# A two-layer mixer and expert kernel: order of the opening (mean square, normalised state, first projection blocks)

### What does this kernel compute?

```
mod_p = silu(c_ctx) @ ada_w[i] + ada_b[i]        # context tokens; mod_s with c for latent tokens
sh1, sc1, g1, sh2, sc2, g2 = split(mod, 6)
h = rms_norm(x, norm1_g[i]) * (1 + sc1) + sh1    # rms_norm: x * rsqrt(mean(x*x) + EPS) * g
y, x, qkv, z, a_raw, b_raw = split(h @ ab_w_in)  # a_raw, b_raw: the 32 "tail" columns
qkv = silu(dwconv(qkv, ...)); xc = dwconv(x_br, ...)
g = -exp(a_log) * softplus(a_raw + dt_bias); beta = sigmoid(b_raw)
```

### What does the change do?

The mean square's matmuls go to PE after the fourth of the eight modulation units. VectorE normalises the state before it copies the last pair of units' rows, so that only scale and shift follow the modulation. The two first releases of `proj_read` are given by ScalarE before the norm instead of after the tail rows, so that blocks 0 and 1 may follow the tail projection directly. ScalarE's padded copies no longer wait for `group_start`; that wait, and the two gate weight loads behind it, go to its block 3. To allow this the padded tiles are placed ahead of the region that the tail's buffers share.

```diff
-        xc = tk(4 * T, 4, T)
         pad = [tk(390) for _ in range(2)]
+        tail_at = tk.at[0]
+        xc = tk(4 * T, 4, T)
...
-        tk.at[0] = shared
+        tk.at[0] = tail_at
         tw = tk(KD * P, KD, P)
...
             for i in range(ADA_FIRST):
                 ...
                 modulate(n, bank[i // 2][...], range(KD)).then_inc(free[n], 1)
+                if i == 3:
+                    mean_square(0)
             for n in range(4):
                 pe.wait_ge(mod_rows, n + 1)
                 turn_rows(...)
-            mean_square(0)
             pe.wait_ge(tail_loaded, 16)
...
+            act.sem_inc(proj_read, 2)
             norm(0)
             link(A(arow, v("arow"), ACT.Exp))
             act.wait_ge(tail_done, 1)
             ...
             link(A(tabs, tabs, ACT.Ln, bias=1.0))
-            act.sem_inc(proj_read, 2)
             with act.Fori(0, HG) as g:
-                act.wait_ge(group_start, g + 1)
-                load_gate_weights(0)
-                load_gate_weights(1)
                 for b in range(28):
                     ...
+                    if b == 3:
+                        act.wait_ge(group_start, g + 1)
+                        load_gate_weights(0)
+                        load_gate_weights(1)
...
+            def normalize(k):
+                return TT(normed[:, k, :], xT[:, k, :], rstd, ALU.mult).then_inc(normed_done, 1)
...
                 for k in range(KD):
-                    TT(normed[:, k, :], xT[:, k, :], rstd, ALU.mult).then_inc(normed_done, 1)
+                    if n:
+                        normalize(k)
                     if k - 1 in NORM_DVE:
                         affine(k - 1)
...
             for n in range(4):
                 i = 2 * n + 1
+                if n == 3:
+                    dve.wait_ge(rstd_done, 1)
+                    for k in range(KD):
+                        normalize(k)
                 dve.wait_ge(free[i % RING], 2 + i // RING)
                 V.tensor_copy(mrow[:, n * 512:(n + 1) * 512], bank[n][:]).then_inc(mod_rows, 1)
```

More of the change, by code:

```diff
@@ L262, in build @@
         shared = tk.at[0]
+        pad = [tk(390) for _ in range(2)]
+        tail_at = tk.at[0]
         xc = tk(4 * T, 4, T)
-        pad = [tk(390) for _ in range(2)]
         acc = tk(387)
@@ L608, in turn_rows @@
                 last.then_inc(mod_turned, 1)
[L610 to L616, removed]
             def wait_h(n, k):
@@ L641, in mean_square @@
                 last.then_inc(ms_done, 1)
-            mean_square(0)
+            for i in range(ADA_FIRST):
+                n = i % RING
+                pe.wait_ge(loaded[n], 16 * (1 + i // RING))
+                modulate(n, bank[i // 2][:, (i % 2) * 256:(i % 2) * 256 + 256], range(KD)).then_inc(free[n], 1)
+                if i == 3:
+                    mean_square(0)
+            for n in range(4):
+                pe.wait_ge(mod_rows, n + 1)
+                turn_rows(bank[7][:, 8 * n:8 * n + 8], mrow[:, 512 * n:512 * n + 512], 4)
             pe.wait_ge(tail_loaded, 16)
@@ L1294, in norm @@
                     for k in NORM_ACT:
-                        act.wait_ge(normed_done, 10 * n + k + 3)
+                        act.wait_ge(normed_done, 10 * n + k + 3 if n else KD + 2)
                         for q, t0, tn in SEGS:
@@ L1757, in norm @@
                 TS(gain, sc, 1.0, None, ALU.add).then_inc(normed_done, 1)
-                dve.wait_ge(normed_done, 10 * n + 1)
+                dve.wait_ge(normed_done, 10 * n + (1 if n else KD + 1))
                 TT(gain, gain, bc3(gn, 2), ALU.mult).then_inc(normed_done, 1)
@@ L1762, in affine @@
                 def affine(k):
-                    dve.wait_ge(normed_done, 10 * n + k + 3)
+                    dve.wait_ge(normed_done, 10 * n + k + 3 if n else KD + 2)
                     for q, t0, tn in SEGS:
```

### What did one profiled run look like?

The page is one execution under the profiler, slowest core; times in us unless marked ns, Lnnn a source line. Parts: engine busy times, 40 slices in busy tenths (PEclk is TensorE's granted clock), DMA queues, the critical chain, the costliest instruction groups (busy, mean ns, idle before and its releaser), DMA issues.

```text
span 1792.7 us, 19855 instructions
## 1 busy us (share of the span) xinstructions
PE 1569.7 (88%) x7352; PEld 931.4 (52%) x7352; DVE 525.9 (29%) x1292; ACT 471.9 (26%) x893; POOL 146.3 (8%) x188
## 2 busy tenths in 40 slices
PE   5798988979998897996999998499999879999974
PEld 3464566745556685545433333457776554333324
DVE  1657732335675232013000000263332330000002
ACT  1325532222454222022111111254331311111111
POOL 0000011200000111001000000103232010000001
PEclk8899966679998666997999999789999979999997
DMA  9121235232224463136699997600303557999962
GB/s 366 61 92 59 95 141 189 90 129 77 83 71 145 155 235 136 48 131 262 249 406 402 412 387 302 234 5 12 153 12 128 202 190 277 402 413 397 402 250 106
DMA packets 65334, 354.20 MB, mean 198 GB/s; under 512 B 7952, under 2 KB 8208, under 8 KB 28240
## 3 DMA queue, kind: packets, MB, share of 16 engines
q1 hardware_dynamic: 47888, 316.13, 45.0%
q10 hardware_dynamic: 13888, 24.13, 4.0%
q0 software_dynamic: 3456, 12.58, 1.9%
HBM read 331.30 MB, written 27.27 MB: 200 GB/s over the span
## 4 chain that ended last, share of the span: by engine, by line
PE 69%; DMA 10%; DVE 9%; ACT 5%; issue 4%; SPq 1%; ACTq 0%; POOL 0%; DVEq 0%; POOLq 0%
PE bank L721 9%; PE bank L962 8%; PE bank L980 5%; PE bank L1013 5%; PE bank L896 5%; DMA work<-ws 5%; DMA ring<-ws 4%; PE bank L1174 3%; PE bank L601 3%; PE bank L1025 3%; PE bank L1250 2%; PE bank L1185 2%; PE bank L607 2%; PE bank L950 2%; PE bank L826 1%
## 5 line engine op out<-in xcount | busy, mean ns | idle before, releaser
L721 PE MATMUL bank<-hT,ring 128*128 128x384 f32 x768 | 269.6, 509 | 16.6 <-issue 10.6
L721 PEld LDWEIGHTS bank<-hT,ring 128*128 128x128 f32 x768 | 150.5, 200 | 126.7 <-issue 26.8
L2195 DVE TENSOR_TENSOR work<-bank,work 128x512 f32<-128x512 f32 x12 | 8.3, 693 | 307.7 <-PE bank L962 307.7
L962 PE MATMUL bank<-work 128*128 128x512 f32 x192 | 91.5, 630 | 6.4 <-DMA work<-ws 6.1
L962 PE MATMUL bank<-ring,work 128*128 128x512 f32 x192 | 89.3, 618 | 8.5 <-DMA ring<-ws 8.5
L896 PE MATMUL bank<-mix,ring 128*128 128x384 f32 x256 | 85.0, 496 | 8.7 <-DVE mix L2065 8.7
L1174 PE MATMUL bank<-hT,ring 128*128 128x384 f32 x256 | 86.9, 500 | 2.0 <-ACT work L1579 1.4
L601 PE MATMUL bank<-ring,small 128*32 128x256 f32 x768 | 71.7, 529 | 18.1 <-DMA ring<-ws 18.1
L980 PE MATMUL bank<-work 128*64 128x512 f32 x320 | 75.5, 597 | 5.7 <-DMA work<-ws 5.7
L2197 DVE TENSOR_TENSOR work<-bank,work 64x512 f32<-64x512 f32 x20 | 13.7, 684 | 223.0 <-ACT work L1507 145.7
L896 PEld LDWEIGHTS bank<-mix,ring 128*128 128x128 f32 x256 | 49.6, 194 | 44.0 <-DVE mix L2065 9.3
(11 more groups left out here) (382 smaller groups left out, 2438.4 us busy)
## 6 DMA issues: line engine op xcount, KB each, us to landing
ring<-ws SPq DMA_DIRECT2D x192, 1024.0 KB, 8.9
work<-ws SPq DMA_DIRECT2D x96, 1024.0 KB, 14.0
y_slots<-work ACTq DMA_DIRECT2D x24, 256.0 KB, 5.9
x_slots<-s_gla SPq DMA_DIRECT2D x22, 256.0 KB, 6.9
work<-x_slots ACTq DMA_DIRECT2D x40, 128.0 KB, 6.8
y_slots<-work ACTq DMA_DIRECT2D x40, 128.0 KB, 7.7
work<-x_slots ACTq DMA_DIRECT2D x16, 256.0 KB, 8.0
work<-lruw_in ACTq DMA_DIRECT2D x8, 256.0 KB, 2.7
```

Of the source, the lines that this page charges most:

```text
L721: last = mm(bank[b % 2][:, 0:T], w[:, b % 2, k, :], hT[:, k, :], start=(k == 0), stop=(k == KD - 1))
L962: last = mm(bank[2 + kind][:], xg[p % 2][:, k, :], w[:, k % 4, :], start=(k == 0), stop=(k == KD - 1))
```

### What were the times without the change?

| | |
|---|---|
| time, median of 3 runs | 1793.92 us (1790.57 to 1795.79) |
| profiled execution: its time, its span | 1794.58 us, 1792.7 us |
| PE busy | 1569.7 us (88% of the span) |
| VectorE busy | 525.9 us (29%) |
| ScalarE busy | 471.9 us (26%) |
| mean granted TensorE clock | 0.885 of full speed |
| chain that ended last | PE 69%, DMA 10%, DVE 9%, ACT 5%, issue 4% |

### Did it help?

The kernel now needs 0.67% less time.

The changed kernel takes 1780.93 us (median of 6 runs, 1778.44 to 1783.12), the kernel before 1794.19 us (median of 6, 1786.29 to 1796.97). The ratio is 0.9933, with a 95% interval of 0.9915 to 0.9951: by this ratio about 12 us, between 9 and 15, are off the time. Its profiled execution took 1781.69 us, with a span of 1779.6 us.

What follows compares the result with a forecast made beforehand. Nothing at its limit where the change acts; the opening is one serial chain through PE, ScalarE and VectorE. Block 3 starting 9 to 12 us earlier, with perhaps 1 to 2 us of clock, gave 1782.5 us, between 1777 and 1788.

Steps and rivals of the forecast that it cites:

- Only modulation, gain and one scale-and-shift remain ahead of the tail, 1.5 us.: Between turned rows and tail projection, 11.0 us before, only modulation, gain and one scale-and-shift remain, estimated at 1.5 us.
- The squares delay the last units and eight normalised tiles delay the last copy, so the turned rows end 0.5 to 4 us later.: In the opening, 6.93 us of squares and eight tiles at 0.5 us each make the turned rows end 0.5 to 4 us later.
- Blocks 0 and 1 lose their 3.81 us wait by the early release, but the norm sum behind block 2 holds PE until the first convolution has been run.: Behind the tail, the 3.81 us wait goes, but block 2's norm sum holds PE for the first convolution, awaiting VectorE's tail rows.
- The hand-off from VectorE's tail rows by way of ScalarE's copy to the first convolution, 3.09 us, goes away.: The 3.09 us hand-off before the first convolution goes; convolution starts 8.5 to 12 us earlier, block 3 9 to 12 us earlier.
- PE with shorter pauses may gain 1 to 2 us of clock.: PE running with shorter pauses may add 1 to 2 us by a higher clock.
- The lead stays, and group 1, the second pass of the projection loop, adds nothing.: From block 3 on the chain is as before and the gain should stay; nothing expected in group 1.
- A lower clock in later stages eats the gain, 18 us for each hundredth: Busy PE gets a lower clock in later stages; a hundredth costs near 18 us, giving about 1800 us; slower, chance 0.03.

### Why was the prediction right?

The main cause of the measured 12 us: the sum of squares, with ScalarE's reciprocal root behind it, left the serial chain of the opening. Before, both stood between the turned modulation rows and the tail projection; after, they run while the weight units of the modulation still arrive. With the squares alone moved the kernel took 1782.41 us against 1793.64. With only the early release of the first two blocks and ScalarE's earlier copies changed, and the squares left in place, it took 1791.66 us, which can't be told from before.

The blocks are the products of the projection loop behind the tail, counted from 0. Block 4 began at 86.78 us before and at 75.36 us after. The sum at block 4, from the two timelines, is 9.46 us between turned rows and tail (11.04 to 1.58), 0.25 us of turned rows that ended earlier, 0.03 in the tail projection, and 1.68 us from the tail's end to block 4 (30.52 to 28.84): 11.42 us. Of the 9.46, the squares and the root are 8.73 and the normalised state 0.73, by the kernel with the squares alone.

The steps of the prediction:

- *Only modulation, gain and one scale-and-shift remain ahead of the tail, 1.5 us.* Right: 1.58 us.
- *The squares delay the last units and eight normalised tiles delay the last copy, so the turned rows end 0.5 to 4 us later.* This term was mis-sized: they ended 0.25 us earlier (36.81 against 37.06). Its price, 6.93 us for the squares, came from a stretch at a mean granted clock of 0.78. Among the units they took 5.43 us at a granted clock of 1.00, and the next three units 2.80 us together, where one had taken up to 1.94 us; so PE caught up, and the eighth unit still waited 0.77 us for its weights. The normalised tiles put the last copy off by 1.75 us, to 34.12, while PE was still turning the rows of the earlier units. The tail started 9.71 us earlier; 5.5 to 9 had been forecast.
- *Blocks 0 and 1 lose their 3.81 us wait by the early release, but the norm sum behind block 2 holds PE until the first convolution has been run.* Right. With the early release alone taken back from the changed kernel it took 1779.84 us, no more than the full change.
- *The hand-off from VectorE's tail rows by way of ScalarE's copy to the first convolution, 3.09 us, goes away.* Right: 0.14 us is left. Block 3 began 13.3 us earlier; 9 to 12 had been forecast.
- *PE with shorter pauses may gain 1 to 2 us of clock.* Nothing of it was left behind the tail. Blocks 0, 1 and 2 took 15.64 us together, where blocks 0 and 1 alone had taken 12.28. But this only made PE idle later: 3.98 us ahead of the norm sum, and then block 3 at a granted clock of 0.74 took 7.32 us instead of 5.43. Of the 13.3 us at block 3, 11.42 were left at block 4.
- *The lead stays, and group 1, the second pass of the projection loop, adds nothing.* Right as far as the traces show: 11.42 us at block 4, 12.04 at the first expert products. The step to 13.38 at the end isn't shown to be the change's: on the way it fell to 9.05.
- *A lower clock in later stages eats the gain, 18 us for each hundredth*, was the way to the other side. It didn't come: the mean granted clock of the profiled executions was 0.885 before and 0.891 after. Nor is the gain only a higher clock. Executions at 0.891 took 1793.65 and 1793.73 us before and 1781.69 after; at 0.893 they took 1789.31 and 1791.69 before and 1779.71 to 1783.12 after, so 9 to 12 us remain at the same clock. The price was too high: a straight line through 14 executions of the kernel before gives about 9 us for a hundredth.

That the forecast came so close is partly luck, since two misses offset each other. Block 3 began 13.3 us earlier because the turned rows were not late, and its lower clock then took 1.89 us back.

The stretches that carry the clock readings, first the squares in the kernel before, then the squares and block 3 in the changed kernel (columns: stretch, its length, busy time and count of PE, PEld, DVE, ACT, POOL, granted clock, DMA share, GB/s):

```profile
37.00:44.00 7.00, 6.86 (x17) 3.65 (x16) 0.54 (x3) 0.11 (x1) 0.00 (x0) 0.78 1.02 428
```

```profile
21.70:27.10 5.40, 5.40 (x23) 2.98 (x20) 0.69 (x1) 0.00 (x0) 0.00 (x0) 1.00 1.02 426
...
67.40:74.70 7.30, 7.30 (x18) 3.93 (x18) 3.48 (x6) 0.52 (x1) 0.83 (x1) 0.74 0.00 1
```

A clock of 1.00 is the upper of the two levels, 2.4 GHz; 0.74 is a mean of both, with PE at 1.2 GHz for part of the block after its wait.

What stays open: how much of the early release and ScalarE's earlier copies reaches the end. Counted from the tail's end to block 4, they give 1.68 us together in the changed kernel, 2.55 us together with the squares left where they were, and 2.50 us for the copies without the release. The intervals of the times are wider than that, and with only the squares and the normalised state moved the kernel took 1781.0 us.

### What carries over to other kernels?

Work that depends on none of the loads an engine waits for belongs among those waits, where it costs nothing as long as the last load still ends the stretch; measure the gain by the distance between the two neighbours it leaves. Before an early release is counted, find what its consumer waits for next: here three blocks ran ahead into a wait on the same slow rows, and in both traces PE came out of it partly at the lower clock (block 3 took 7.32 and 7.10 us instead of 5.43).

### What did the runs show of the hardware?

The same order of matmuls isn't granted the same clock each time. In the kernel where only the early release and ScalarE's earlier copies were changed, the order up to the tail projection is that of the kernel before, yet the 32 turning matmuls behind the units took 6.99 us against 5.51, and the tail started 3.59 us later. Where the squares stood among the units, the turning took 5.17 us in the changed kernel, 3.97 in the same kernel without the early release, 5.38 with only the squares and the normalised state moved, and 3.73 with the squares moved alone. These four are all shorter than the two with the squares behind; whether the new place of the squares does that isn't shown. Rows for the two extremes, the columns as above, first the squares moved alone, then early release and earlier copies alone:

```profile
31.70:35.40 3.70, 3.70 (x36) 3.64 (x32) 0.69 (x1) 0.00 (x0) 0.00 (x0) 1.00 0.89 317
```

```profile
32.50:39.40 6.90, 6.90 (x37) 6.90 (x33) 0.69 (x1) 0.00 (x0) 0.00 (x0) 0.50 0.99 387
```

All of it ran at the upper level in the one, and all at the lower in the other. Absolute starts in the opening thus lay up to 3.6 us apart in two executions of one order, and distances behind the disturbed piece are the safer measure. The Trainium skill, "TensorE: Matmul & The Clock Gate", Part 1, says that one kernel's count of slow matmuls differs from run to run; the traces agree, with 5.51 and 6.99 us for the same turning matmuls in the same order.

ScalarE's function table load took 1.28 us in both places read here: in the hand-off before, at 72.68, it lay on the chain; after, it came at 50.41, while PE was still at work on the first blocks. The Trainium skill, "ScalarE: Activation LUTs", section "What ACT_TABLE_LOAD costs", gives about 1283 ns for the load and about 1380 ns for a drain beside it. The trace agrees with the first, and shows no such drain: ScalarE was idle for 0.17 us ahead of the load at 50.41 and for 0.03 us behind it.
